# Three-layer block on one Trainium2 core: the second layer's matrix memory by chunks with a carried state, its attention head by head

### What is the reference?

```python
z = hn @ w_in    # 384 q latent, 256 kv latent, 32 k_pe, 256 mq, 256 mk, 512 mv, 512 mo, 4 mi, 4 mf
# attention: 8 heads, 64 + 32 columns of q and k, 64 of v, 512 tokens
q = (rmsnorm(q_lat, g_qa) @ w_q_up); kv = (rmsnorm(kv_lat, g_kva) @ w_kv_up)
q, k = per-head rmsnorm of 64 and 32 columns, gains g_q, g_k, rope on the 32; k_pe shared by all heads
y_c = softmax(causal(q k^T * 96 ** -0.5)) v
# matrix memory (mLSTM): 4 heads, 64 of q and k, 128 of v
a = cumsum(log_sigmoid(f)); d[t, s] = a[t] - a[s] + i[s] for s <= t
m[t] = max(a[t] + m_before, max_s d[t, s])
num[t] = sum_s exp(d[t, s] - m[t]) (q[t] . k[s]) v[s]; den[t] = the same sum without v
h[t] = num[t] / max(|den[t]|, exp(-m[t]))
y_d = sigmoid(mo) * rmsnorm(h, g_mh)
out = concat(y_c, y_d) @ w_out
```

### Which lines change?

The memory is computed by four chunks of 128 tokens with a carried state. The gates are handled as rows of 4 heads x 512 tokens: cumulative sums and the running maximum by scans on VectorE, and the decay weights by one 512-column product per head and one exponential per chunk. Scores are made transposed, keys by queries, so nothing is transposed behind them, and the sum of the weights is a 129th column of ones beside v. Attention goes head by head: all ten 128-column blocks of scores of a head in three `stream` banks, exponentials with the query's norm as their scale, ten transposes in three groups, and the values as tokens by 64, scaled by `1/den` when they are read; the output is transposed two heads at a time. The norm of q is applied as that scale and that of k by ScalarE before the transposes; the gains are applied as per-partition scales when the transposed q (ScalarE) and k (VectorE) are copied. The memory's steps stand between the heads. The units' order changes: latents, small, `mq`, `mk` (10 units), then `mla_up`, then `mv` and `mo` (8 units) with the preparation of memory and attention between their parts. The sigmoid of `mo` becomes a tanh.

The diff, cut to its core:

```diff
-    ("odd_in", 18, 18, 2),
-    ("mla_up", 4, 16, 0),
-    ("mlstm", 0, 0, 65),
-    ("mla", 0, 0, 92),
+    ("odd_in", 10, 10, 4),
+    ("mla_up", 4, 16, 1),
+    ("odd_tokens", 8, 8, 9),
+    ("mla", 0, 24, 74),
+PROB_AT = {0: 0, 2: P, 1: 4 * P, 3: 6 * P}
+PROB_PARTS = ((0, (0, 2)), (4 * P, (1,)), (6 * P, (3,)))
+VX = P + 1
+def beside_head(n):
+    if n == 0:
+        return [("scores", h) for h in range(MLSTM_HEADS)]
+    if n == 1:
+        return [("state", 2 * c + a) for c in range(NT - 1) for a in range(2)]
+    if n in (2, 3):
+        return [("hidden", 2 * c + e) for c in range(2 * n - 4, 2 * n - 2) for e in range(2)]
+    if n == 6:
+        return [("hy", h) for h in range(MLSTM_HEADS)]
+    if n == 7:
+        return [("y", j) for j in range(3)]
+    return []
 def mla_order():
+    order = [("q", 0), ("k", 0), ("q", 1), ("k", 1)]
+    for n in range(MLA_HEADS):
+        if n + 2 < MLA_HEADS:
+            order += [("q", n + 2), ("k", n + 2)]
+        if n:
+            order.append(("out", n - 1))
+        order += beside_head(n) + [("turned", 3 * n + part) for part in range(3)]
+    return order + [("out", MLA_HEADS - 1), ("y", 3)]
...
 TensorE, odd_in():
+                together(u, g, 3, hn_in, hn_wait("norm_mix1"))
+                norm_sum("norm_mix1")
+                features(u + 3, g + 3, 1)
+                factor_row("norm_mix1")
+                features(u + 4, g + 4, 1)
...
+                for j, (at, b) in enumerate(((36, 4), (32, 0))):
+                    o = work.bank(m + 2 + j)[0:4, :]
+                    nc.tensor.matmul(o, ident[0:40, at:at + 4], small[0:40, :], start=True, stop=False)
+                    nc.tensor.matmul(o, row("b_gate", b, 4)[0:1, :], ones[0:1, 0:1].to_broadcast([1, T]), ...
+                features(u + 9, g + 9, 1)
...
+            def odd_tokens():
+                after = {0: lambda: token_rows(), 1: lambda: (token_weights(0), token_weights(1)),
+                         2: lambda: (token_weights(2), token_weights(3)), 3: lambda: (token_inter(0), token_inter(1))}
+                token_outs(u, g, after=after)
+                after = {0: lambda: (token_keys(0), token_keys(1)), 1: lambda: head_turn(0), 3: lambda: (head_turn(1), head_scores(0))}
+                token_outs(u + 4, g + 4, after=after)
...
 TensorE, mla():
+                for n in range(MLA_HEADS):
+                    if n + 1 < MLA_HEADS:
+                        head_scores(n + 1)
+                    if n + 2 < MLA_HEADS:
+                        head_turn(n + 2)
+                    if n:
+                        head_out(n - 1)
+                    if n == 0:
+                        chunk_scores(0)
+                        chunk_scores(1)
+                    if n == 1:
+                        for c in range(NT - 1):
+                            for a in range(2):
+                                chunk_state(c, a)
+                    if n in (2, 3):
+                        for c in range(2 * n - 4, 2 * n - 2):
+                            chunk_hidden(c)
+                    if n == 6:
+                        pe.wait_ge(hv_ready, NT)
+                        for h in range(MLSTM_HEADS):
+                            turn_chunk("hy", h, hv)
+                    if n == 7:
+                        for j in range(3):
+                            turn_out(j)
+                    head_turned(n)
...
 TensorE, odd_out():
-                together(u, g, 2, y_in, wait_y, order)
+                together(u, g, 2, y_in, wait_y, order, {1: lambda: head_out(MLA_HEADS - 1), 3: lambda: turn_out(3)})
...
 ScalarE:
+            def head_scores(head):
+                scalar.wait_ge(m_ready, head + 1)
+                for part, (lo, tiles) in enumerate(PROB_PARTS):
...
+                        x = nc.scalar.activation(prob[:, head % 2, at:at + (i + 1) * P], stream.bank(n)[:, at - lo:at - lo + (i + 1) * P],
+                                                 ACT.Exp, scale=q_rstd[:, head, i:i + 1], bias=neg_m[:, c:c + 1],
+                                                 accum_out=den[:, c:c + 1])
...
 ScalarE, mla(), per n: head_scores(n + 1); head_turn(n + 2); n == 4: four squares of hv, a table load;
 n == 6: y_halves of hy 0 to 3; n == 7: y_halves of y 0 to 2; take_turned(n), third group; n == 5: rsqrt_guess(16)
 VectorE, odd_in(), the end:
+                take_mk(0)
...
+                for c in range(NT):
+                    tile = slice(c * P, (c + 1) * P)
+                    steps.did(nc.vector.tensor_tensor_scan(cum_f[:, tile], ones[0:4, :], log_f[:, tile], 0.0, ALU.mult, ALU.add))
...
+                steps.did(nc.vector.tensor_tensor_scan(row_m, log_f, row_r, 0.0, ALU.add, ALU.max))
...
+                take_mk(1)
 VectorE, mla():
+                for n in range(MLA_HEADS):
+                    if n + 1 < MLA_HEADS:
+                        head_scores(n + 1)
+                    if n + 2 < MLA_HEADS:
+                        head_turn(n + 2)
+                    if n:
+                        take_out(n - 1)
...
+                    take_turned(n)
+                    if n == 5:
+                        rsqrt(16)
+                        dve.wait_ge(rstd_ready, calls[0])
+                        for t in range(NT):
+                            hv_scale(t)
```

989 lines of the change are left out of this document (516 added, 473 removed).

### What did one profiled run look like?

One profiled execution on the slowest core, in us unless ns is written; L12 is line 12 of the kernel. 1 busy time (PEld: TensorE's weight loads), 2 busy tenths in 40 slices (PEclk: granted clock), 3 DMA queues, 4 the chain that ended last, 5 costly groups with the idle time before them and its releaser, 6 DMA issues.

```text
span 2219.1 us, 25691 instructions
## 1 busy us (share of the span) xinstructions
PE 2109.6 (95%) x9829; PEld 1724.2 (78%) x9829; DVE 848.3 (38%) x1403; ACT 491.2 (22%) x954; POOL 1495.2 (67%) x797
## 2 busy tenths in 40 slices
PE   7999999999999878999999999999997988999996
PEld 5888888888787655888888887787886767888885
DVE  4342222111424886222221133865336335555302
ACT  5122111012321433211110133233101133222101
POOL 7787777778777200687777777554486865777773
PEclk9999999999999889999999999999998989999998
DMA  4233333333222000333333332111232322222332
GB/s 157 86 95 95 95 95 98 105 95 100 86 89 86 22 1 1 100 95 95 96 101 102 96 99 86 67 58 53 61 96 76 100 76 75 96 95 95 99 96 71
DMA packets 63781, 187.89 MB, mean 85 GB/s; under 512 B 6712, under 2 KB 16208, under 8 KB 63696
## 3 DMA queue, kind: packets, MB, share of 16 engines
q1 hardware_dynamic: 62496, 184.08, 26.2%
q10 hardware_dynamic: 1200, 2.63, 0.4%
HBM read 184.59 MB, written 2.10 MB: 84 GB/s over the span
## 4 chain that ended last, share of the span: by engine, by line
PE 88%; DVE 8%; ACT 1%; POOL 1%; issue 1%; DMA 1%; SPq 0%; DVEq 0%; ACTq 0%
PE stream_bank L791 27%; PE stream_bank L793 27%; PE stream_bank L792 27%; PE work_bank L1102 1%; PE work_bank L1308 1%; DVE s_arena L2111 1%; PE work_bank L785 1%; PE work_bank L1267 0%; POOL s_ring_low L696 0%; PE work_bank L1202 0%; PE work_bank L1092 0%; PE work_bank L773 0%; DVE s_arena L2109 0%; DVE s_arena L2450 0%; DVE s_arena L2320 0%
## 5 line engine op out<-in xcount | busy, mean ns | idle before, releaser
L694 POOL TENSOR_TENSOR s_ring_high<-s_ring,s_zero 128x1024 fp32r<-128x1024 f32 (+2 forms) x362 | 655.8, 1812 | 658.4 <-DMA s_ring<-in_w_up 169.0
L696 POOL TENSOR_TENSOR s_ring_low<-s_ring,s_ring_high 128x1024 fp32r<-128x1024 f32 (+2 forms) x362 | 830.0, 2293 | 28.4
L791 PE MATMUL stream_bank<-s_hn,s_ring_high 128*128 128x512 f32 x1672 | 657.5, 393 | 6.5 <-DVE s_hn L1859 3.8
L792 PE MATMUL stream_bank<-s_hn,s_ring_high 128*128 128x512 f32 x1672 | 653.5, 391 | 0.0
L793 PE MATMUL stream_bank<-s_hn,s_ring_low 128*128 128x512 f32 x1672 | 653.5, 391 | 0.0
L791 PEld LDWEIGHTS stream_bank<-s_hn,s_ring_high 128*128 128x128 f32 x1672 | 315.2, 189 | 73.7 <-issue 7.1
L793 PEld LDWEIGHTS stream_bank<-s_hn,s_ring_low 128*128 128x128 f32 x1672 | 315.0, 188 | 67.3
L792 PEld LDWEIGHTS stream_bank<-s_hn,s_ring_high 128*128 128x128 f32 x1672 | 315.3, 189 | 65.6
L792 PE MATMUL stream_bank<-s_act,s_ring_high 128*128 128x512 f32 x528 | 205.4, 389 | 0.0
L791 PE MATMUL stream_bank<-s_act,s_ring_high 128*128 128x512 f32 x528 | 205.4, 389 | 0.0
L793 PE MATMUL stream_bank<-s_act,s_ring_low 128*128 128x512 f32 x528 | 205.4, 389 | 0.0
(11 more groups left out here) (379 smaller groups left out, 2403.9 us busy)
## 6 DMA issues: line engine op xcount, KB each, us to landing
s_ring<-in_w_up SPq DMA_DIRECT2D x132, 512.0 KB, 3.5
s_ring<-in_w_down SPq DMA_DIRECT2D x24, 512.0 KB, 3.5
s_ring<-in_w_merge SPq DMA_DIRECT2D x24, 512.0 KB, 3.6
s_ring<-in_w_down SPq DMA_DIRECT2D x24, 448.0 KB, 3.3
s_ring<-in_w_ple SPq DMA_DIRECT2D x20, 512.0 KB, 3.5
s_ring<-in_w_odd SPq DMA_DIRECT2D x17, 512.0 KB, 3.5
s_ring<-in_w_even SPq DMA_DIRECT2D x16, 512.0 KB, 3.5
s_ring<-in_w_gla SPq DMA_DIRECT2D x13, 512.0 KB, 3.2
```

Source lines behind the costliest of these rows:

```text
L694: nc.gpsimd.tensor_tensor(hi, ring[:, s, 0:n], zero[:].to_broadcast([P, n]), ALU.add).then_inc(w_high, 1)
L696: nc.gpsimd.tensor_tensor(ring_low[:, s, 0:n], ring[:, s, 0:n], hi.bitcast(F32), ALU.subtract).then_inc(split_ready[s], 1)
L791: nc.tensor.matmul(o, w(0), x(0), start=start, stop=False)
L792: nc.tensor.matmul(o, w(0), x(1), start=False, stop=False)
```

### How fast was the old version?

| | |
|---|---|
| median of 3 runs | 2218.73 us (2218.24 to 2219.38) |
| the profiled execution | 2220.8 us |
| its span | 2219.1 us |
| TensorE busy, matmul | 2109.6 us, 95% of the span |
| VectorE busy | 848.3 us, 38% |
| ScalarE busy | 491.2 us, 22% |
| GpSimd busy | 1495.2 us, 67% |
| granted TensorE clock, mean | 0.98 of full speed |
| chain that ended last | TensorE 88%, VectorE 8% |

### What happened to the run time?

New time over old: 0.9818, so faster.

The kernel before took 2219.06 us in the runs beside the change, the changed kernel 2178.93 us (four runs, 2173.24 to 2183.52); the ratio is 0.9818, 95% interval 0.9806 to 0.9829. Run once more as a yardstick for the experiments (`control`, five runs) it took 2178.7 us, ratio 0.9819. So 40 us are won where 48 were forecast, and the time lies 8 us above the predicted 2171, inside the range.

What follows compares the result with a forecast made beforehand. Waits between engines, no engine being full, were taken to set the pace; 64.7 + 26.3 + 55.6 + 81.4 + 2.6 = 230.6 us against 285.3, 54.7 won, 7 taken back (3 clock, 4 handovers): 2171 us, range 2152 to 2193.

Steps and rivals of the forecast that it cites:

- mla_up: Stage after the input product: 26.3 us, including 2 us waiting at the fourth tile for take_mk(1) behind VectorE's gate scan chain.
- odd_tokens: Stage ahead of the head loop: eight units, 43.6 us, plus 12 of small TensorE work, nothing waiting: 55.6 us.
- n = 6, 7: Last two loop iterations: 17.2 and 6.4 us; TensorE waits for VectorE's scaling of hv, then head 7's work stands in line.
- rival 2: Gate and normalising chains: every small VectorE instruction waits for one GpSimd split, 37 us together, kernel 2208; 4 in 100.
- the walk: The forecast's part-by-part tracing of the stretch from input product to output product; some 40 handovers of 0.1 us left out.
- row-halved products may run side by side: Chunk scores: products with K = 64 may overlap, not priced, would give back up to 3 us.
- steady head: A head without memory work: scores, last maximum, exponentials, query copy, handover and two transpose groups close a 7.0 us loop.
- The last head inside the output product: 2.6 us of the last head's work falls inside the output product, whose 4 us of products cover it.
- 3 for the clock: Allowance of 3 us for 61 us of TensorE work in the loop at a granted clock of about 0.95.
- Rival 1: Attention loop runs serially: 11.5 us per head, loop 122 us instead of 81, kernel about 2200 to 2212; 13 in 100.
- rival 4: Memory and attention work isn't less; as much waiting as before (57 us), only 15 us won, kernel 2204; 3 in 100.
- 3 (low clock, slower than before): TensorE at 1.2 GHz through the loop and products in front: 106 us more, 2277, granted clock under 0.83; 3 in 100.

Runs made afterwards that it cites:

- gates_full: The changed kernel with its four small gate-row products replaced by full 128x128 products of the same width (other numbers come out): 2173.2 us, ratio 0.9803.
- best: The changed kernel with the edits of hv_early, chunk scores ahead of head 1's scores, and ScalarE's query copy ahead of the exponentials: 2158.4 us, ratio 0.9733.
- hv_early: The changed kernel with VectorE's hv sums in iteration 4, hv scaling in pairs ending iterations 5 and 6, hy transposes in 7: 2165.1 us, ratio 0.9781.

### Why was the prediction right, and where it was not?

The forecast's stretch, 228 us before what it took back (7 us), against the control's and, where the clock stayed at 1.00, `gates_full`:

| part | forecast | control | at full clock |
|---|---|---|---|
| `odd_in` | 64.7 | 64.9 | 64.9 |
| `mla_up` | 26.3 | 25.0 | 25.0 |
| `odd_tokens` with the first scores | 55.6 | 60.8 | 57.6 |
| n = 0 | 10.3 | 12.8 | - |
| n = 1 | 10.4 | 9.2 | 9.2 |
| n = 2, 3 | 22.9 | 29.8 | 25.15 |
| n = 4, 5 | 14.2 | 15.75 | 15.0 |
| n = 6, 7 | 23.6 | 25.15 | - |
| sum | 228.0 | 243.4 | |

- *`odd_in`*: right to 0.2 us, where the clock stays up; 3.5 more in the first profile.
- *`mla_up`*: no wait at the fourth tile. The gate chain ended at 664.7 in the control, not at 668, and `take_mk(1)` at 665.4, ahead of the bank's want at 667.1 (662.4 and three tiles of 1.56). The 512-column scan took 1.21, not 1.4. The port cost one instruction here and there, as the earlier trace rows had it: in the gate chain L2204 took 2.42 us and one of the four 128-column scans 2.55, where the other three took 0.39 to about 0.5; in the chain of the latents' norm before it two small ones took 1.84 and 1.97, where the like take 0.2. The Trainium skill's rule ("SBUF — State Buffer", section "Who interferes with whom") names the pair of kinds rightly; rival 2, which read it as every instruction, is refuted by the TensorE that is never idle from 662 to 748 in the control.
- *`odd_tokens`*: 2.0 over at full clock, the weights at 1.37 each (1.05 and 0.32) in place of 1.1, inter 2.0 in place of 1.7 and the first scores 2.56 in place of 2.4; 0.5 is not accounted for. The makers were in time, nothing waited. 3 more are the clock, 0.94.
- *n = 0*: the walk does not name that head 1's scores wait for head 0's exponentials, 2.0 us, since three of the four `stream` banks hold head 0, nor the dip behind it, 1.7; against them stand 1.4 of chunk scores (next point). Together 2.3 of the 2.5.
- *n = 1 and the chunk scores*: here the unpriced "row-halved products may run side by side" fits what was measured, for products halved by columns too. In `best` the sixteen chunk scores take 2.0 us at full clock (748.03 to 750.01), 0.12 each, where a 128-column score with 96 rows takes 0.24; the twelve state products, 64 columns wide, 1.5 (760.70 to 762.17) against 2.6 in the walk.
- *n = 2, 3*: 2.2 over at full clock (a wait of 1.1 each ahead of the first hidden product, which the profile calls issue and which ends when ScalarE's query copy does, at 792.36 in the first profile; and 0.6 and 0.8 for VectorE), then 4.6 of clock.
- *steady head*: 7.5 for 7.0, by 0.2 of scores (2.56) and handovers. The loop that closes on itself was read rightly: with the query copy moved it falls to 6.7.
- *n = 6, 7*: the mechanism as forecast (`hv`, then maxima, exponentials and halves in line), 1.5 short. But the wait for `hv` was 3.3 us, not 4 and more, with one of 2.0 behind it, and up to 8.5 us of these 25 are the clock, which the walk had at full speed but for the 3 us taken back.
- *The last head inside the output product*: the 2.6 us forecast for it did not show. From the first output product to the end the control took 1335.8 us, the kernel before 1336.3, and executions differ by more than 2.6 there.

The walk without a clock gives, up to iteration 6, 204.4 us; `gates_full`, whose clock dipped only once in that stretch, needed 209.6 (597.5 to 807.1), and 4 had been taken back for handovers: the walk and its handovers hold. So the step that failed is the term "3 for the clock (61 us of TensorE work in the loop at about 0.95...)". By the table of dips it was up to 20 us in the control and 25 in the first profile (some of it while TensorE waited anyway), and it lay not in the loop alone but in the dense products behind the gate rows and weights, which the forecast had at 1.00. Its size was taken from the two stages before, where the dips cost 13.6 and the products are the like; the change has fewer waits but more small products in a row, and the clock did not get better. In the rows of the table that both have, the control is 8.6 us longer than `gates_full` (3.2, 4.65 and 0.75), and that is about the whole miss, 243.4 against 228 and the 7 taken back.

That the time lies in the range is partly luck. Its 22 us upwards stood for longer waits in the loop and a stall in `mla_up`; the stall did not come, and at full clock the loop's waits were not much longer (iterations 2 to 5 together 3 us over). What filled the room was the clock, for which the range had nothing beyond the 3.

Four of the prediction's numbers do not hold by themselves. The steady head's terms add up to 6.9, not 7.0. Rival 1's terms add up to 11.1 us per head, so its loop is 119 us and its time 2209. A range of 2152 to 2193 is a gain of 26 to 67 us, not 30 to 68. And the 57 us of waiting in rival 4 are the length of the two stages less TensorE's work as it was counted; the profile has TensorE idle for 31.2 of them, the rest is mostly the low clock (up to 13.6).

*Rivals.* 1 (serial loop): iterations 1 to 5 took 7.5 to 13.3 in `gates_full` and 7.5 to 17.0 with dips in the first profile, loop 93, not 122. 3 (low clock, slower than before): its mechanism is the one at work, at a fifth of its size; the clock over the stretch was 0.90 in the first profile, not under 0.83. The reason given against it, that the dense parts stood at 1.00, was the wrong comfort. 4: the loop's TensorE idle is 15.3 (92.7 - 77.45), against 31.2 in the two stages before, so the work is less and the waits too.

### To carry to other kernels

Price a stretch of small float32 products (few rows or columns) not by their own time alone: here the dense products behind them ran at half the clock for 4 to 8 us in most executions, without idle time, and not in the others; so look at several executions before explaining 5 us. A burst on one engine cost least here when its reader came later: splitting VectorE's 5.4 us burst and moving its reader by one iteration won more than reordering around it (15.5 against 20.2 us for the last two iterations), and an engine's copy that frees a bank belongs ahead of its long work. Two waits in one loop cover for each other; undo both before judging either (of iterations 0 and 1 each alone won about 1 us, both together 6.7).

### What did the runs show of the hardware that was not expected?

- The granted clock went to its lower level with TensorE busy without a gap: four float32 products of 512 columns with 40 and 1 rows and 4 columns (3.8 us), or pairs with 4 rows (2.8 us). The Trainium skill ("TensorE: Matmul & The Clock Gate", section "HAM oscillation — how this bites in real kernels") tells of idle gaps between groups of products; the dips in the tail and at the loop's start agree with it in that they come behind waits (1.9 to 4.7 us), those ahead of the loop do not.
- The steady head with its 18 transposes and a wait of 0.6 us (iteration 5), and `best`'s iterations 0 and 1 with 150 small pieces and no wait, ran at 1.00 throughout.
- Products with 64 rows, the two halves of the array by turns, took half the time each: 0.12 us in place of 0.24 for 128 columns.
- The spread from run to run was not the same for all programs: nine to eleven runs of the kernel before spread over 6 to 8 us, four of the change over 10, five of `hv_early` over 17.5, five of `best`, on the same chip as these, over 0.9.
